# The final rows of a transformer layer stored in eight pieces by two queues

## The edit

SyncE's six stores become four on SyncE's queue (prompt rows 0 to 127 as 512, 512 and 1024 columns, and the first half of the sample columns) and four on GpSimd's queue (prompt rows 128 to 255 in the same way, and the second half of the sample columns). The scalings of 1024 columns on VectorE and on ScalarE become two of 512 columns each. The scaling of the samples' last 512 columns, from PSUM, moves from VectorE to ScalarE.

```diff
--- before.py
+++ after.py
@@ -645,7 +645,7 @@
     sq2, sqs2, ssq2, xn_a, xn_v, xn_h = sem("sq2"), sem("sq2_sum"), sem("ssq2"), sem("rms2_root"), sem("xn_made"), sem("xn_hi")
     xn_l, rms_v = sem("xn_lo"), sem("rms_mean")
     f = {k: sem("ffn_" + k) for k in ("evac", "pad", "conv", "silu", "h", "hhi", "hlo", "add", "tap")}
-    fin = {k: sem("fin_" + k) for k in ("sq", "sqs", "ss", "ms", "mt", "mr", "r", "w", "t", "ev", "half", "x7", "y0", "y1", "out", "nt", "ne", "no")}
+    fin = {k: sem("fin_" + k) for k in ("sq", "sqs", "ss", "ms", "mt", "mr", "r", "w", "t", "ev", "half", "x7", "y0", "y1", "out", "out_g", "nt", "ne", "no")}
 
     links = {"V": 0, "A": 0, "G": 0}
 
@@ -815,16 +815,14 @@
                 load(d % RING, down_source(NB - 1, d), None)
 
             samples = O["ys"].rearrange("b t d -> (b t) d")
-            for ready, count, out, tile_ in (
-                    ("y0", 1, O["yp"][0, 0:P, 0:1024], yo[:, 0, 0:1024]),
-                    ("y1", 1, O["yp"][0, P:SEQ, 0:1024], yo[:, 1, 0:1024]),
-                    ("y0", 2, O["yp"][0, 0:P, 1024:2048], yo[:, 0, 1024:2048]),
-                    ("y1", 2, O["yp"][0, P:SEQ, 1024:2048], yo[:, 1, 1024:2048]),
-                    ("y0", 3, samples[:, 0:1024], yo[0:NS, 2, 0:1024]),
-                    ("y0", 4, samples[:, 1024:2048], yo[NS:P, 2, 0:1024])):
-                sp.wait_ge(fin[ready], count)
+            for count, out, tile_ in (
+                    (1, O["yp"][0, 0:P, 0:512], yo[:, 0, 0:512]),
+                    (2, O["yp"][0, 0:P, 512:1024], yo[:, 0, 512:1024]),
+                    (3, O["yp"][0, 0:P, 1024:2048], yo[:, 0, 1024:2048]),
+                    (4, samples[:, 0:1024], yo[0:NS, 2, 0:1024])):
+                sp.wait_ge(fin["y0"], count)
                 sp.dma_start(out, tile_).then_inc(fin["out"], 16)
-            sp.wait_ge(fin["out"], 16 * 6)
+            sp.wait_ge(fin["out"], 16 * 4)
 
 
         @block.scalar
@@ -1187,10 +1185,13 @@
             act.wait_ge(fin["r"], 1)
             act.wait_ge(fin["ev"], 9)
             root_ = sm("rsx", P, 1, 2)
-            act.activation(yo[:, 1, 0:1024], yo[:, 1, 0:1024], ACT.Copy, scale=root_).then_inc(fin["y1"], 1)
+            for at_ in (0, 512):
+                act.activation(yo[:, 1, at_:at_ + 512], yo[:, 1, at_:at_ + 512], ACT.Copy, scale=root_).then_inc(fin["y1"], 1)
             act.activation(yo[:, 1, 1024:1536], yo[:, 1, 1024:1536], ACT.Copy, scale=root_)
             act.wait_ge(fin["t"], 11)
             act.activation(yo[:, 1, 1536:2048], psA[:, 1, :], ACT.Copy, scale=root_).then_inc(fin["y1"], 1)
+            act.wait_ge(fin["t"], 12)
+            act.activation(yo[NS:P, 2, 512:1024], psA[NS:P, 2, :], ACT.Copy, scale=sm("rsx", P, 2, 3)[NS:P]).then_inc(fin["y1"], 1)
 
         @block.vector
         def _(dve):
@@ -1797,14 +1798,13 @@
                 return dve.tensor_scalar(out, out if src is None else src, small[rows, cols["rsx"][0] + t:cols["rsx"][0] + t + 1], None, ALU.mult)
 
             every, low, high = slice(0, P), slice(0, NS), slice(NS, P)
-            scale(every, 0, slice(0, 1024)).then_inc(fin["y0"], 1)
+            for at_ in (0, 512):
+                scale(every, 0, slice(at_, at_ + 512)).then_inc(fin["y0"], 1)
             scale(every, 0, slice(1024, 1536))
             dve.wait_ge(fin["t"], 10)
             scale(every, 0, slice(1536, 2048), psA[:, 0, :]).then_inc(fin["y0"], 1)
             scale(low, 2, slice(0, 1024)).then_inc(fin["y0"], 1)
-            scale(high, 2, slice(0, 512))
-            dve.wait_ge(fin["t"], 12)
-            scale(high, 2, slice(512, 1024), psA[high, 2, :]).then_inc(fin["y0"], 1)
+            scale(high, 2, slice(0, 512)).then_inc(fin["y0"], 1)
 
 
         @block.tensor
@@ -2594,6 +2594,17 @@
                     .then_inc(fin["no"], 16)
             for p in range(7):
                 square_sum(p, fin["sq"], fin["sqs"])
+            samples = O["ys"].rearrange("b t d -> (b t) d")
+            for count, out, tile_ in (
+                    (1, O["yp"][0, P:SEQ, 0:512], yo[:, 1, 0:512]),
+                    (2, O["yp"][0, P:SEQ, 512:1024], yo[:, 1, 512:1024]),
+                    (3, O["yp"][0, P:SEQ, 1024:2048], yo[:, 1, 1024:2048]),
+                    (4, samples[:, 1024:2048], yo[NS:P, 2, 0:1024])):
+                pool.wait_ge(fin["y1"], count)
+                if count == 4:
+                    pool.wait_ge(fin["y0"], 5)
+                pool.dma_start(out, tile_).then_inc(fin["out_g"], 16)
+            pool.wait_ge(fin["out_g"], 16 * 4)
             pool.wait_ge(fin["no"], 16 * 9)
             pool.wait_ge(gs_out, 16 * 7)
             pool.wait_ge(st_out, 32)
```

## The program it belongs to

```python
x = x + jnp.concatenate([att, gdn], axis=-1) @ w_out
f, fconv_new = _conv_ffn(_rmsnorm(x, rms_ffn_w), w_up, ffn_conv_w, ffn_conv_b, w_down, ffn_conv_prev)
x = x + f
...
y_prompt = _rmsnorm(xp, final_norm_w)   # (1, 256, 2048) f32: 2.10 MB
y_sample = _rmsnorm(xs, final_norm_w)   # (8, 8, 2048) f32: 0.52 MB
```

## Where the time went without the edit

| what | us |
|---|---|
| median of 3 runs | 1634.09 |
| the profiled execution, its own time | 1633.22 |
| span of that execution in the trace | 1631.5 |
| PE busy | 1610.1 |
| DVE busy | 1037.3 |
| ACT busy | 627.6 |
| POOL busy | 225.9 |
| reciprocal of the roots (DVE L1791) starts | 1621.39 |

### Its profile

One profiled execution on the slowest core, in us unless ns is written; L12 is line 12 of the kernel. 1 busy time (PEld: TensorE's weight loads), 2 busy tenths in 40 slices (PEclk: granted clock), 3 DMA queues, 4 the chain that ended last, 5 costly groups with the idle time before them and its releaser, 6 DMA issues.

```text
span 1631.5 us, 30727 instructions
## 1 busy us (share of the span) xinstructions
PE 1610.1 (99%) x12847; PEld 1571.0 (96%) x12847; DVE 1037.3 (64%) x1651; ACT 627.6 (38%) x794; POOL 225.9 (14%) x354
## 2 busy tenths in 40 slices
PE   7999999999999999999999999999999999999997
PEld 7999989999999999999999999999999999999997
DVE  5675688557444555776656576666666666666666
ACT  6553334323443343733333333333333333333334
POOL 1122322223112121310000000000000101010004
PEclk9999999999999999999999999999999999999999
DMA  8444453446655566445444544445444444444442
GB/s 247 138 143 132 136 162 111 130 137 227 213 168 202 183 201 206 145 142 154 155 149 148 154 145 154 148 146 158 145 155 145 152 152 146 155 145 153 142 156 85
DMA packets 230954, 255.59 MB, mean 157 GB/s; under 512 B 9412, under 2 KB 220934, under 8 KB 230816
## 3 DMA queue, kind: packets, MB, share of 16 engines
q1 hardware_dynamic: 217856, 220.12, 43.8%
q0 software_dynamic: 10272, 32.24, 5.7%
q10 hardware_dynamic: 2688, 1.27, 0.3%
HBM read 242.48 MB, written 12.69 MB: 156 GB/s over the span
## 4 chain that ended last, share of the span: by engine, by line
PE 94%; DVE 4%; DMA 1%; issue 1%; ACT 0%; SPq 0%; DVEq 0%; POOLq 0%; POOL 0%
PE ps_proj L1823 23%; PE ps_proj L1825 22%; PE ps_proj L1824 22%; PE ps_small L1823 6%; PE ps_small L1825 6%; PE ps_small L1824 6%; PE ps_small L1865 2%; DVE w_lo L1209 1%; DVE conv_acc L1252 1%; DMA x_raw<-in_x_sample_dram 0%; PE ps_small L2103 0%; PE ps_proj L1865 0%; PE ps_small L2199 0%; PE ps_small L2217 0%; PE ps_small L1998 0%
## 5 line engine op out<-in xcount | busy, mean ns | idle before, releaser
L1823 PE MATMUL ps_proj<-x_hi,w_hi 128*128 128x320 f32 x2432 | 763.1, 314 | 1.0 <-issue 0.7
L1825 PE MATMUL ps_proj<-x_hi,w_lo 128*128 128x320 f32 x2432 | 751.8, 309 | 0.0
L1824 PE MATMUL ps_proj<-x_lo,w_hi 128*128 128x320 f32 x2432 | 751.5, 309 | 0.0
L840 ACT ACTIVATE w_hi<-w_raw 128x1024 fp32r<-128x1024 f32 x408 | 431.8, 1059 | 718.0 <-PE ps_proj L1825 522.3
L1209 DVE TENSOR_TENSOR w_lo<-w_raw,w_hi 128x1024 fp32r<-128x1024 f32 x408 | 497.6, 1223 | 304.5 <-ACT w_hi L840 304.0
L1823 PEld LDWEIGHTS ps_proj<-x_hi,w_hi 128*128 128x128 f32 x2432 | 457.0, 188 | 11.8 <-issue 8.9
L1824 PEld LDWEIGHTS ps_proj<-x_lo,w_hi 128*128 128x128 f32 x2432 | 457.2, 188 | 0.3
L1825 PEld LDWEIGHTS ps_proj<-x_hi,w_lo 128*128 128x128 f32 x2432 | 456.8, 188 | 0.0
L1823 PE MATMUL ps_small<-hid_hi,w_hi 128*128 128x320 f32 x704 | 217.5, 309 | 0.0
L1825 PE MATMUL ps_small<-hid_hi,w_lo 128*128 128x320 f32 x704 | 217.1, 308 | 0.0
L1824 PE MATMUL ps_small<-hid_lo,w_hi 128*128 128x320 f32 x704 | 217.0, 308 | 0.0
(11 more groups left out here) (351 smaller groups left out, 1154.7 us busy)
## 6 DMA issues: line engine op xcount, KB each, us to landing
w_raw<-in_w_up_dram SPq DMA_DIRECT2D x176, 512.0 KB, 3.5
w_raw<-in_w_in_dram SPq DMA_DIRECT2D x112, 512.0 KB, 4.1
w_raw<-in_w_down_dram SPq DMA_DIRECT2D x88, 512.0 KB, 3.5
w_raw<-in_w_out_dram SPq DMA_DIRECT2D x32, 512.0 KB, 3.7
k_pages<-in_cache_k_dram POOLq DMA_DIRECT2D x32, 256.0 KB, 3.7
v_pages<-in_cache_v_dram POOLq DMA_DIRECT2D x32, 256.0 KB, 4.5
state_s<-in_state_gdn_dram POOLq DMA_DIRECT2D x8, 512.0 KB, 6.0
out_ss_dram<-state_s POOLq DMA_DIRECT2D x8, 512.0 KB, 3.8
```

Of the source, the lines that this page charges most:

```text
L840: act.activation(whi[:, slot], raw[:, slot], ACT.Copy).then_inc(hi_done, 1)
L1823: pe.matmul(o, hi, rhs_hi[:, k0 + kk_, :], start=first and kk_ == 0, stop=False)
L1824: pe.matmul(o, hi, rhs_lo[:, k0 + kk_, :], start=False, stop=False)
L1825: ins = pe.matmul(o, lo, rhs_hi[:, k0 + kk_, :], start=False, stop=last and kk_ == CQ - 1)
```

## Expected

The prediction took the tail to be bounded by DMA bandwidth plus about 1.7 us of thinning traffic and landing. Its sum was 1634.1 - 0.4 (earlier first store) - 0.3 (evener end) = 1633.4 us, range 1631.8 to 1634.9.

## Timing with the edit

The kernel now needs 0.53% more time.

| kernel | median us | ratio to before, 95% interval | span us |
|---|---|---|---|
| before | 1634.09 | | 1631.5 |
| after | 1642.55 (1641.78 to 1643.61, 5 runs) | 1.0053 [1.0038, 1.0068] | 1640.8 |

A forecast was written before the change was run, and what follows sets the result against it.

The forecast's parts named there:

- the end is set by the final stores: Tail: final stores, not TensorE, set the end; 2.62 MB at 410 GB/s need 6.4 us, plus about 1.7 us.
- the strongest way to slower: Tail: GpSimd's issues stretch, or its last store lands 2 us later than 5.1 us, giving about 1635.5 us.
- GpSimd's four stores are issued back to back from 1622.3, out by 1625.9, and landed by 1631.0 at the latest: GpSimd's queue in the tail: stores take 3.8 to 5.1 us to land, no later than now.
- the first store goes out 0.4 us earlier and moves the whole stream forward: Start of the tail: VectorE scales 512 columns fewer before the first store, 0.4 us gained on the path.
- The 0.3 us for an evener end: End of the tail: VectorE loses its last piece, SyncE's sample-row issues shrink from two to one; 0.3 us gained.
- The bound on the whole: Tail behind the first store: 9 us, its bandwidth part cannot shrink, so a change over 0.2% (3.3 us) is unlikely.

## Afterwards

### Why the prediction was wrong

The prediction said 1633.4 us (1631.8 to 1634.9), with 0.03 for slower by over 0.2%; measured were 1642.55 us against 1634.09.

The main cause: GpSimd's closing drain, an instruction behind the last one that the kernel writes for this engine. It takes 8.1 us, and it starts once GpSimd's own program is through. Before the change GpSimd was done 15 us ahead of the end and the drain was hidden; the change gave it stores and a wait for their landing, so the drain begins at 1632.5 us of the span, after the last byte has moved, and the program waits for it until 1640.6 us. Three runs show it. One added wait on GpSimd in the kernel before, with no store moved, made it 6.8 us slower (1640.46 us against 1633.64). The changed kernel without this drain took 1634.32 us. The changed kernel with a drain placed early, where matmuls hide it, took 1633.77 us in its one execution, beside a kernel before of 1633.39 us; a part of that is luck, since what comes ahead of the final scalings was early there, and from the reciprocal that releases them to the end it took 0.9 us more than before the change.

- That the end is set by the final stores: right for the kernel before, and the step that failed as soon as it was carried over. The prediction took the landing of the last store for the end of the program, whichever engine issues it. For SyncE that holds, since its closing drain takes 0.007 us. For GpSimd 8.1 us follow. Nothing in the sum, nor in the strongest way to slower that it named (a last store landing 2 us later, 1635.5 us), had a term for what an engine still does behind its last wait, though the drain of 8.26 us stood in the trace of before, among the rows of the line that closes the block.
- That GpSimd's four stores are issued back to back from 1622.3, out by 1625.9, and landed by 1631.0 at the latest: they went out and landed later. Each issue took 0.54 to 0.60 us and not 0.89, but the first began at 1623.47, the later ones waited for their scalings, and the last was out at 1626.9. The last landed at about 1632.4. The stores of the changed kernel, KB each and us from issue to landing:

```profile
out_yp_dram<-y_rows SPq DMA_DIRECT2D x2, 256.0 KB, 2.3
out_yp_dram<-y_rows POOLq DMA_DIRECT2D x2, 256.0 KB, 3.6
out_yp_dram<-y_rows SPq DMA_DIRECT2D x1, 512.0 KB, 4.3
out_yp_dram<-y_rows POOLq DMA_DIRECT2D x1, 512.0 KB, 6.2
out_ys_dram<-y_rows SPq DMA_DIRECT2D x1, 256.0 KB, 5.2
out_ys_dram<-y_rows POOLq DMA_DIRECT2D x1, 256.0 KB, 6.0
```

  The last took 6.0 us where 5.1 us was the slowest of GpSimd's stores of 512 KB earlier in the span. The prediction also added its 5.1 us to the end of the last issue, while this time counts from the issue's start (1626.35 plus 6.0 us is 1632.35, and GpSimd's wait was passed at 1632.4). All this is worth little: from the reciprocal that releases the scalings to the last landing it took 10.1 us, before 9.7 us, so 0.4 us and not 8. The Trainium skill, Perfetto Trace Analysis, section "DMA Instruction — SWDGE (GPSIMD)", says that the profiled end of such an issue is the end of making the descriptors and not of moving the data; the trace agrees, with 0.54 us of issue and 6.0 us to landing. The Trainium skill, DMA: Bandwidth & Descriptors, section "Latency and other measured facts", has GpSimd's path starting later than SyncE's (about 1 us against 0.6 us); the rows agree in direction, 3.6 us against 2.3 us for 256 KB, though GpSimd's two stores shared the DMA engines with SyncE's, whose first went out 0.28 us ahead of them.
- That the first store goes out 0.4 us earlier and moves the whole stream forward: half right. Counted from the reciprocal it went out 0.95 us behind instead of 1.21 us, so 0.26 us earlier. But the stream did not end earlier: with all eight stores on SyncE's queue the time was 1633.67 us against 1633.64, ratio 1.0002 [0.9992, 1.0012]. There the smaller pieces moved at 385 and 375 GB/s in the first two full microseconds, in the kernel before it was 410 and 397, which loses 47 KB or 0.1 us, and the thin stretch near the end stayed (242 GB/s from 1629 to 1630 us). From the reciprocal to SyncE's last wait it took about 9.7 us in both.
- The 0.3 us for an evener end: not seen. The stretch from 1629 to 1630 us moved 217 GB/s before and 209 after.
- The bound on the whole (only 9 us of tail, so a loss of over 3.3 us is unlikely) failed with the first step: it bounded what was on the path, not what could come onto it.

### What to carry to other kernels

Before you give an engine the last work of a program, read what it does behind its last instruction: compare when each engine's closing drain starts and ends with the end of the span. An engine that finishes early can hide microseconds that no busy time, no chain and no DMA row shows. If GpSimd must store late, a drain placed earlier, where other engines cover it, took the bill in the one execution with late stores that was tried; if the last stores are bound by bandwidth anyway, as here, leave them on SyncE's queue.

### What the runs showed of the hardware

- GpSimd's drain behind a program with DMA issues is no short barrier, and its length follows what the engine's queue has had to do since the last drain. At the start of the program, ahead of any DMA, it took 0.18 us. Less the time that it waits for an arithmetic instruction still running, it took 7.86 us in the kernel before and 7.83 us in the kernel with one wait more, which both issue 119 DMAs from GpSimd, and 8.08 us with 123 of them. In proportion to the issues that would be 8.1 us. After four stores alone it took 0.38 us, with nothing 0.05 us: 0.08 us for each store, where the whole program gives 0.07 us for each DMA. Packets (10272 before, 10656 after) and bytes (32.24 and 33.55 MB) fit about as well as issues; the runs do not tell them apart, and the proportion rests on two steps of four stores each. The Trainium skill, VectorE: DVE Perf Modes, section "The DRAIN you can't avoid", speaks of drains of about 12 ns on all five engines, from the code that the runtime puts ahead of and behind a kernel. The closing drains here stand in the program itself: SyncE's, 7 ns, is of that size, GpSimd's, at the same line, is not.
- The same drain was 9.5 us long when it ran beside the transfers of its own four stores, and 8.1 us when they had landed. The reason is open.
- Pieces of 512 columns (2 KB in each row) were stored at 375 to 385 GB/s with the DMA engines full, those of 1024 columns at 397 to 410 GB/s. These are the first two full microseconds of one trace each, both with all stores on SyncE's queue.
